# Turning a tile's outputs back: 32 quarter-size matmuls against 8 full transpositions

## The diff under test

The 32 matmuls of one turn, each of a 64x64 block against a 64x64 identity with the result put on the block's own partitions, become 8 transpositions of 128x128. A full transposition also swaps the two halves, head of the pair (p) with chunk (c), so ScalarE's single copy of 128 partitions becomes four copies of 64 partitions, which put each 64x64 block in its place.

```diff
         def pe_turn_y(pe, t, j):
 
-            wait_free(pe, j)
             w_chain(pe, t, "scaled")
-            for g in range(KT):
-                for c in range(2):
-                    for p in range(2):
-                        rows = slice(p * HD, (p + 1) * HD)
-                        at0 = t * P + c * HD
-                        mm = nc.tensor.matmul(bank(j, g // 4)[rows, (g % 4) * P + c * HD:(g % 4) * P + (c + 1) * HD],
-                                              R[rows, g, at0:at0 + HD], CC["I64"][rows, :], start=True, stop=True)
-            mm.then_inc(filled, 2)
+            pe_transposes(pe, j, [(bank(j, g // 4)[:, (g % 4) * P:(g % 4 + 1) * P], R[:, g, t * P:(t + 1) * P])
+                                  for g in range(KT)])
...
         def act_turned_y(eng, t, j):
             wait_filled(eng, j)
-            act(R[:, :, t * P:(t + 1) * P].rearrange("p (e g) n -> p e g n", e=2),
-                both(j).rearrange("p e (g n) -> p e g n", g=4), ACT.Copy).then_inc(emptied[j % 4], 2)
+            for c in range(2):
+                for p in range(2):
+                    src = both(j)[c * HD:(c + 1) * HD].rearrange("v e (g p n) -> v e g p n", g=4, p=2)[:, :, :, p, :]
+                    at0 = t * P + c * HD
+                    ins = act(R[p * HD:(p + 1) * HD, :, at0:at0 + HD].rearrange("p (e g) n -> p e g n", e=2), src, ACT.Copy)
+            ins.then_inc(emptied[j % 4], 2)
```

## What the kernel has to compute

```python
S = S * w_t[:, :, None, :] + sa[..., None] * b_t[:, :, None, :] + v_t[..., None] * k_t[:, :, None, :]
y_t = jnp.einsum('bhvk,bhk->bhv', S, r_t)
...
mu = jnp.mean(y, axis=-1, keepdims=True)
var = jnp.mean(jnp.square(y - mu), axis=-1, keepdims=True)
y = ((y - mu) * lax.rsqrt(var + GN_EPS)).reshape(B, T, D) * gn_w + gn_b
```

## Baseline

| what | before |
|---|---|
| median of 3 runs | 1417.59 us |
| lowest and highest | 1412.03 and 1418.1 us |
| the profiled execution, its own time | 1419.58 us |
| its span | 1417.8 us |
| TensorE busy | 1374.5 us (97%) |
| VectorE busy | 899.3 us (63%) |
| ScalarE busy | 658.9 us (46%) |
| chain that ended last | PE 92%, DVE 4%, ACT 2%, issue 1% |

### Its profile

One profiled execution on the slowest core, in us unless ns is written; L12 is line 12 of the kernel. 1 busy time (PEld: TensorE's weight loads), 2 busy tenths in 40 slices (PEclk: granted clock), 3 DMA queues, 4 the chain that ended last, 5 costly groups with the idle time before them and its releaser, 6 DMA issues.

```text
span 1417.8 us, 33734 instructions
## 1 busy us (share of the span) xinstructions
PE 1374.5 (97%) x14984; PEld 1336.2 (94%) x14984; DVE 899.3 (63%) x1170; ACT 658.9 (46%) x893; POOL 29.3 (2%) x28
## 2 busy tenths in 40 slices
PE   6999999999999898999999999999999999999998
PEld 4899998988989897899999999999999999999997
DVE  6855267686875548576655657666677766645553
ACT  3533246464644535564444444434544454543443
POOL 0000002020110000000000000000000000000000
PEclk8999999999999978999999999999999999999999
DMA  4323200000031202576555554554555556446551
GB/s 127 108 90 110 75 1 3 3 3 3 3 52 39 69 31 89 159 227 194 181 184 188 173 168 149 160 164 152 176 182 171 168 168 194 150 157 200 158 169 63
DMA packets 178705, 172.42 MB, mean 122 GB/s; under 512 B 22656, under 2 KB 176584, under 8 KB 178562
## 3 DMA queue, kind: packets, MB, share of 16 engines
q1 hardware_dynamic: 178562, 170.28, 38.3%
HBM read 165.09 MB, written 5.18 MB: 120 GB/s over the span
## 4 chain that ended last, share of the span: by engine, by line
PE 92%; DVE 4%; ACT 2%; issue 1%; DMA 0%; ACTq 0%; SPq 0%; DVEq 0%
PE ps L1111 55%; PE ps L601 11%; PE ps L682 7%; PE ps L647 4%; PE ps L630 2%; PE ps L860 1%; PE ps L766 1%; PE ps L1136 1%; PE ps L869 1%; PE ps L695 1%; PE ps L812 1%; PE ps L1012 1%; PE ps L934 1%; DVE wkv_P1T L2015 1%; PE ps L850 1%
## 5 line engine op out<-in xcount | busy, mean ns | idle before, releaser
L1303 ACT ACTIVATE w_hi<-w_raw 128x1024 fp32r<-128x1024 f32 x272 | 273.4, 1053 | 451.6 <-PE ps L1111 412.9
L1759 DVE TENSOR_TENSOR w_lo<-w_raw,w_hi 128x1024 fp32r<-128x1024 f32 x272 | 321.1, 1222 | 61.8 <-ACT w_hi L1303 61.6
L1111 PE MATMUL ps<-hidden_hi,w_hi 128*128 128x256 f32 (+1 forms) x1024 | 297.7, 291 | 0.1
L1111 PE MATMUL ps<-xs_hi,w_hi 128*128 128x256 f32 (+1 forms) x1024 | 296.4, 289 | 0.0
L1111 PE MATMUL ps<-hidden_lo,w_hi 128*128 128x256 f32 (+1 forms) x1024 | 295.9, 289 | 0.0
L1111 PE MATMUL ps<-xs_lo,w_hi 128*128 128x256 f32 (+1 forms) x1024 | 295.6, 289 | 0.0
L1111 PE MATMUL ps<-hidden_hi,w_lo 128*128 128x256 f32 (+1 forms) x1024 | 294.5, 288 | 0.0
L1111 PE MATMUL ps<-xs_hi,w_lo 128*128 128x256 f32 (+1 forms) x1024 | 294.2, 287 | 0.0
L1111 PEld LDWEIGHTS ps<-hidden_hi,w_hi 128*128 128x128 f32 x1024 | 193.1, 189 | 2.2 <-DVE hidden_lo L2440 1.8
L1111 PEld LDWEIGHTS ps<-hidden_lo,w_hi 128*128 128x128 f32 x1024 | 193.0, 188 | 0.3
L1111 PEld LDWEIGHTS ps<-xs_hi,w_hi 128*128 128x128 f32 x1024 | 192.9, 188 | 0.2
(11 more groups left out here) (370 smaller groups left out, 1971.0 us busy)
## 6 DMA issues: line engine op xcount, KB each, us to landing
w_raw<-in_ffn_w SPq DMA_DIRECT2D x128, 1024.0 KB, 5.2
w_raw<-in_rwkv_w_rkv SPq DMA_DIRECT2D x12, 1024.0 KB, 5.5
w_raw<-in_rwkv_w_o SPq DMA_DIRECT2D x8, 1024.0 KB, 5.2
x_rows<-in_x_prompt SPq DMA_DIRECT2D x4, 512.0 KB, 5.4
smp_state_rows<-in_state_wkv SPq DMA_DIRECT2D x8, 256.0 KB, 6.2
out_wkv_sample<-smp_state_out SPq DMA_DIRECT2D x8, 256.0 KB
out_y_prompt<-y_rows SPq DMA_DIRECT2D x4, 512.0 KB
pool_w_whole<-in_pool_w SPq DMA_DIRECT2D x1, 1024.0 KB, 9.9
```

What stands on the lines that cost most here:

```text
L1111: mm = nc.tensor.matmul(bank(j, m)[:, 0:w], wt[:, k, m * P:(m + 1) * P], xt, start=(k == 0 and wt is wh and xt is xh), stop=(k == KT - 1 a ...
L1303: act(WHI[b][:, 4 * e:4 * e + 4], RAW[u % 2][:, 4 * e:4 * e + 4], ACT.Copy).then_inc(whi_half, 1)
L1759: tt(WLO[b][:, ks], RAW[u % 2][:, ks], WHI[b][:, ks].bitcast(F32), SUB).then_inc(wlo_half, 1)
```

## Forecast, written ahead of the run

The prediction took TensorE to bound the kernel: PE gives back 0.8 us three times and about 1.0 us once, ScalarE's extra copies hide, so 3.4 us (0.24%) in sum: 1414.2 us, range 1408 to 1420 us.

## Timing with the edit

The edit hardly moved the run time (-0.31%).

| what | before | after |
|---|---|---|
| median of 22 runs each | 1416.76 us | 1411.87 us |
| lowest and highest | 1409.86 and 1419.82 us | 1407.74 and 1415.05 us |
| ratio after / before, 95% interval | | 0.9969 (0.9958 to 0.998) |
| the profiled execution, its own time | 1419.58 us | 1410.42 us |
| its span | 1417.8 us | 1408.5 us |

The change makes the kernel faster by 0.31%, which is 4.4 us (0.0031 times 1416.76), with an interval of 2.8 to 6.0 us.

A forecast was written before the change was run, and what follows sets the result against it.

The forecast's parts named there:

- TensorE bounds the kernel and the turn lies on its chain four times, so PE time saved there reaches the end: Chain that ended last: 92% PE; turn (line 895) on it four times, 1.84 us in tiles 1 to 3, 2.01 us last.
- Eight transpositions take 1.02 us; the gain is 0.8 us in each of three turns and 1.0 us in the last, 3.4 us: Turn, line 895: eight full 128x128 transpositions, timed at line 755, replace its matmuls; PE gives back 3.4 us in all.
- The turn covers a wait for the state, and 1.02 us still covers it, with perhaps 0.1 us lost: Line 840 reads the state VectorE finishes 0.80 us after the turn's start; perhaps 0.1 us a tile is lost.
- ScalarE's four copies cost about 2.4 us in place of 1.02 us and fit into its idle time: ScalarE behind each turn: four 64x512 copies, about 0.59 us each; the extra 1.4 us hides in idle time.
- A spell of lower clock might move and take 5 us or give 3 to 5 us: Granted clock: one more spell, 15 us at 0.66, with ScalarE late ends about 1422 us; a vanished one gives 3 to 5.

## Afterwards

### Why the prediction was right, and which of its terms were off

The main cause: a turn of a tile's outputs lies on TensorE's critical path, and a transposition of fp32 data is one TensorE instruction where an ordinary fp32 matmul is two. In the traces the turn's 32 quarter matmuls are 64 instructions and take 2.01 us ahead of the sample work, the 8 transpositions are 8 instructions and take 0.88 us. With the transpositions written as ordinary matmuls of the same full-size blocks, and nothing else changed, the turn took 1.78 us there and the kernel 1417.02 us, a ratio of 1.0002 (0.9984 to 1.002) to the kernel before: the size of the blocks gains nothing, the kind of instruction gains all. The Trainium skill, in "FP8 and Floating Point Precision", section "TensorE Precision Notes", has true fp32 as 4 passes through the array. The traces here show two instructions for each fp32 matmul and one for each transposition; how many passes are inside one they don't show.

- *TensorE bounds the kernel and the turn lies on its chain four times, so PE time saved there reaches the end.* Right. With the transpositions issued five times over, each turn grew by 3.49 us in the trace, 14.0 us in all, and the kernel took 1424.58 us, 12.7 us more than the new kernel, which agrees within the runs' uncertainty.
- *Eight transpositions take 1.02 us; the gain is 0.8 us in each of three turns and 1.0 us in the last, 3.4 us.* Right in kind, a little small, and close in the tiles partly by luck. Measured from the start of the turn to the next product of the second chunk, the gains were 0.84, 0.82 and 1.23 us, and 1.13 us at the last turn: 4.0 us. The ratio of the times says 4.4 us (2.8 to 6.0). In a tile the quarter matmuls took 2.01 us, not 1.84 us, since six of their 64 instructions run among the next matmuls (line 840), so the turn became 0.99 us shorter; but the matmuls of line 840 took 0.90 us behind it in place of 0.76 us, a loss of 0.14 us. These two errors of the sum nearly cancel in its 0.8 us. The third turn of the profiled kernel before had 0.4 us more than the first two, with a pause of 0.22 us in which the engine waited for nothing that the profile shows; whether such pauses belong to the quarter matmuls stays open, and without this one the four turns give 3.6 us. And at the last turn eight transpositions took 0.88 us, not 1.02 us: with one transposition left in each turn, that one took 0.26 us in a tile and 0.11 us at the last turn, so the difference lies at the turn's start.
- *The turn covers a wait for the state, and 1.02 us still covers it, with perhaps 0.1 us lost.* Right about the wait. With one transposition of eight left, TensorE stood still for 0.64 us in the same place, and the stretch from turn to product took 3.46 to 3.47 us, where the new kernel takes 3.53 to 3.54 us and a tile with no turn 3.47 us. The new turn ends just as the state is ready. The 0.14 us lost in line 840 has another source: with five times the transpositions, where the state had been ready over 3.5 us earlier, that line took 0.90 us too. The floor of 3.47 us is also why less TensorE work there would bring almost nothing more.
- *ScalarE's four copies cost about 2.4 us in place of 1.02 us and fit into its idle time.* Right. They took 2.40 us, and ScalarE was still idle for 0.60 us ahead of the copy that TensorE waits for. At the last turn its weight splits began 3.34 us after the turn's start in place of 3.04 us, and line 1012 (1005 in the new kernel) covered that with 11.45 us of matmuls. With the four copies put into the kernel before, the ratio was 0.9996 (0.998 to 1.0012); with the one copy put back into the new kernel it was 0.9973 (0.9959 to 0.9987), beside 0.9969 of the new kernel.
- *A spell of lower clock might move and take 5 us or give 3 to 5 us.* It did not decide the result. The spells varied from profile to profile: 256 small matmuls behind the last turn (line 1012) took 12.49 us in the kernel before and in the one with only its copies changed, 12.62 us in the one with ordinary full-size matmuls, and between 11.05 and 12.11 us in the four others. The stretch from the end of the last turn to the end of the first four blocks of matmuls behind it, two of them of the output product, took 23.1 us in the kernel before and in the one with ordinary full-size matmuls, and 21.5 us in the other five, one of them with the old quarter matmuls. The first two are the profiled executions with the lowest mean granted clock, 0.978 (the others have 0.980 to 0.985), so this goes with the clock and not with the turn's instructions; it is part of why the profiled kernel before lay 9.3 us above the new one, when the medians differ by 4.9 us. The measured times let one take the spells out. The kernel before took 1417.8 to 1420.1 us in executions with a mean granted clock of 0.978 or 0.979, and 1412.0 to 1414.8 us at 0.982 or 0.983. Compared at equal mean clock with 44 executions of the kernel before (those measured beside the other kernels told of here), the new kernel is on average 4.0 us faster, and the one with the transpositions five times over 9.7 us slower, 13.8 us above the new kernel: what the chains give, 4.0 and 14.0 us.

### What to carry to other kernels

To turn fp32 data on TensorE, use a transposition and not a matmul against an identity: in the trace the first is one instruction, and the second is two with 64x64 and with 128x128 blocks. It is worth copies that sort the result on an engine with idle time ahead of the copy that matters. Before shortening work that stands between a result and the next use of it, look for the wait that it covers: here the gain per tile could not pass 0.9 us (from 4.37 us to the 3.47 us of a tile with no turn), because the state was ready only then. Measure a gain of 0.3% by the chain between two fixed points of both traces and by many runs, compared at equal mean granted clock where it varies, not by one pair of spans.

### What the runs showed of the hardware

- Thirty-two 64x64 fp32 matmuls (64 instructions, 2.01 us) cost about as much as eight of 128x128 (16 instructions, 1.78 us), although they stream twice as many columns: the quarter blocks, which alternate between row halves, go at the same time in part. Sixteen matmuls of the same shape that all lie on one row half (line 860, 32 instructions) took 2.05 us at the same granted clock of 1.00, 64 ns an instruction, where the alternating ones took 31 ns. The Trainium skill, in "TensorEngine Tiling (Array Packing)", section "Key Properties", says that different tiles can load weights and multiply in parallel; these numbers agree.
- Where the 64x64 matmuls follow the 128x128 transpositions, their weight loads come 0.17 us late, also in the run with the transpositions five times over, where the data they read had long been ready. Their stretch took 0.90 us there and 0.76 us behind the 64x64 matmuls of the old turn. The Trainium skill, in "TensorEngine Tiling (Array Packing)", section "Key Properties", says that a change of tiling mode drains TensorE; the 0.17 us agree with that, but no run took the change away alone.
- Pauses of about 0.2 us inside the stream of small matmuls, each with a loss of 0.4 us up to the next product, stood behind three of the six turns in tiles with 64 instructions (in two profiles), and behind none of the fifteen with 8, 16, 40 or 1 (in five). Pauses of 0.10 to 0.28 us stand in other streams of small matmuls in three of these five profiles, so they are not the old turn's alone. What makes them was not tried.
